# Block merges of a gated delta recurrence done for four heads at once, and gate sums spread from split rows

## The diff under test

Before, each head has matmuls of its own in a merge: 20 float32 matmuls for a visit. After it the blocks of four heads (at 32) or of two heads (at 64) lie one below the other on the 128 rows, with zeros beside them, and a merge takes 8 matmuls. The blocks are brought into this layout by more and smaller loads: 32 a tile and direction where there were 11. TensorE's result for the early half is turned by VectorE, and ScalarE copies the late half into the next operand and into the full W. In the pieces the sum of log gates is made once in rows, split into a high and a low part, and spread over a piece by one wide matmul for a latent piece (one head, four tiles) or six for a context piece (two tiles, two heads), where each head had a float32 matmul and a mask matmul.

```diff
+        B5, V5, B6, V6 = ([m.sb(f"{x}{d}", [P, 2, 2, P]) for d in DIRS] for x in ("a_off32_", "w_second", "a_off64_", "w_late"))
+        W5 = [[m.sb(f"w_full{d}{i}", [P, HEADS, P]) for i in range(2)] for d in DIRS]
         k_, v_, att = ([m.sb(f"{x}{d}", [P, HEADS, P]) for d in DIRS] for x in ("k_tile", "v_tile", "att_tile"))
         S = m.sb("state", [P, 4, Q, P])
-        P5s = [m.sb(f"product32_{i}", [P, Q, P]) for i in range(2)]
-        T6, P6s = ([m.sb(f"{x}{i}", [P, Q, HALF]) for i in range(2)] for x in ("t_early", "product64_"))
-        W5, new4 = [m.sb(f"w_full{c}", [P, Q, P]) for c in range(4)], m.sb("new", [P, 4, Q, P])
...
+        FIRST_DMAS, LATE_DMAS = 2 * (1 + 2 * Q), 2 * 5 + BLOCKS
+
+        CTX_GROUPS = HEADS * CT // Q
+        GROUPED = [[(t, 2 * n + s) for t in range(CT) for s in range(2)] for n in range(CTX_GROUPS)]
+        GROUPED += [[(t, h) for t in range(CT, NT)] for h in range(HEADS)]
+        PIECES = [(n, d) for n in range(len(GROUPED)) for d in DIRS]
+        LAT0 = 2 * CTX_GROUPS
...
-                    for dst, src in ((Td[d], T_dram[u][d]), (Wd[d], W_dram[u][d])):
-                        for b in range(BLOCKS):
-                            p0 = (b * nt + t - t0) * HEADS
-                            sp.dma_start(dst[span(b), :, span(b)], src[p0:p0 + HEADS].rearrange("h (j i) -> j h i", j=BLK)).then_inc(in_loaded[d], 16)
-                    for a, b in OFF[d]:
-                        sp.dma_start(B5[d][span(a), :, span(b)], A_dram[d][span(a), t, :, span(b)]).then_inc(in_loaded[d], 16)
-                    sp.dma_start(B6[d][EARLY[d]], A_dram[d][EARLY[d], t, :, LATE[d]]).then_inc(in_loaded[d], 16)
...
+                    for p, (a, b) in enumerate(OFF[d]):
+                        sp.dma_start(T5[d][:, :, p], T_dram[u][d][row(a)].rearrange("(q h) (j i) -> (h j) q i", q=2, j=BLK)).then_inc(first_loaded[d], 16)
+                        off = A_dram[d][span(a), t, :, span(b)].rearrange("j (q h) i -> j q h i", q=2)
+                        for h in range(Q):
+                            sp.dma_start(B5[d][span(h), :, p, span(h)], off[:, :, h]).then_inc(first_loaded[d], 16)
+                            sp.dma_start(V5[d][span(h), :, p, span(h)], by_group(W_dram[u][d][row(b)])[:, :, h]).then_inc(first_loaded[d], 16)
...
+                    off = A_dram[d][EARLY[d], t, :, LATE[d]].rearrange("j (q r s) i -> j q r s i", q=2, r=2)
+                    for s in range(2):
+                        for b in early_pair(d):
+                            sp.dma_start(T6[d][stacked(s, b), :, :, within(b)], by_two(T_dram[u][d][row(b)])[:, :, :, s]).then_inc(late_loaded[d], 16)
+                        half = slice(s * HALF, (s + 1) * HALF)
+                        sp.dma_start(B6[d][half, :, :, half], off[:, :, :, s]).then_inc(late_loaded[d], 16)
+                        for b in late_pair(d):
+                            sp.dma_start(V6[d][stacked(s, b), :, :, stacked(s, b)], by_two(W_dram[u][d][row(b)])[:, :, :, s]).then_inc(late_loaded[d], 16)
+                    for b in range(BLOCKS):
+                        sp.dma_start(W5[d][g % 2][span(b), :, span(b)], W_dram[u][d][row(b)].rearrange("h (j i) -> j h i", j=BLK)).then_inc(late_loaded[d], 16)
 
                 def load_v(g, d):
...
+                def sum_rows(part):
+                    for t in (range(CT), range(CT, NT))[part]:
+                        at = t * P if part == 0 else (t - CT) * P
+                        for d in DIRS:
+                            last = mm(bank[7 - part][:, :, :].rearrange("p a b -> p (a b)")[d * BLK:d * BLK + HEADS, at:at + P],
+                                      tok[:, t, Q_G, d * HEADS:(d + 1) * HEADS], per["until"][d], start=True, stop=True)
+                    last.then_inc(rows_summed, 1)
...
                 def rowsum(i):
...
-                    for h in range(Q):
-                        mm(psG[i % 2][:, h], rounded[:, 0].bitcast(F32R), rounded[:, 1 + d].bitcast(F32R), start=True, stop=False)
-                        last = mm(psG[i % 2][:, h], col(Q_G, d, t, q * Q + h).broadcast_to([P, P]), per["until"][d], start=False, stop=True)
+                        pe.wait_ge(rows_ready, 1)
+                    if i == LAT0:
+                        pe.wait_ge(rows_ready, 2)
+                    g = psG[i % 2][:, :, :]
+                    spread = lambda k, h: pick[:, k, d, h:h + 1].broadcast_to([P, P]).bitcast(F32R)
+                    mm(g, rounded[:, 0].bitcast(F32R), rounded[:, 1 + d].unsqueeze(1).broadcast_to([P, Q, P]).bitcast(F32R), start=True, stop=False)
+                    if i >= LAT0:
+                        last = mm(g, spread(0, n - CTX_GROUPS), cum_rows[:, CTX:].bitcast(F32R), start=False, stop=True)
+                    else:
+                        for s in range(2):
+                            mm(g[:, s:Q:2], spread(0, 2 * n + s), cum_rows[:, 0:CTX].bitcast(F32R), start=False, stop=False)
+                        for s, (t, h) in enumerate(GROUPED[n]):
+                            last = mm(g[:, s], cum_rows[:, t * P:(t + 1) * P].bitcast(F32R), spread(1, h), start=False, stop=(s == Q - 1))
                     last.then_inc(rowsums, 1)
...
                 def product32(y):
                     g, c, d, t = at_of(y)
-                    pe.wait_ge(in_loaded[d], 16 * IN_DMAS * (g + 1))
+                    pe.wait_ge(first_loaded[d], 16 * FIRST_DMAS * (g + 1))
                     if y == 1:
                         pe.wait_ge(decays, len(PIECES))
-                    elif y:
-                        pe.wait_ge(w_ready, y if y >= 4 else y - 1)
-                    for h in range(Q):
-                        last = mm(merge_bank(y)[0][:, h], B5[d][:, HEAD[c].start + h], Td[d][:, HEAD[c].start + h], start=True, stop=True)
+                    for p in range(2):
+                        last = mm(merge_bank(y, 0)[:, p * BLK:(p + 1) * BLK], B5[d][:, c % 2, p], T5[d][:, c % 2, p], start=True, stop=True)
                     last.then_inc(p5, 1)
...
                 def merge32(y):
                     g, c, d, t = at_of(y)
-                    h0, er = HEAD[c].start, EARLY[d]
-                    flat = merge_bank(y)[0][er].rearrange("p a b -> p (a b)")
                     pe.wait_ge(e5, y + 1)
-                    for h in range(Q):
-                        last = mm(flat[:, h * HALF:(h + 1) * HALF], Wd[d][er, h0 + h, er], P5s[y % 2][er, h, er], start=True, stop=True)
-                    last.then_inc(x1, 1)
-                    for h in range(Q):
-                        last = mm(merge_bank(y)[1][:, h], P5s[y % 2][:, h], Wd[d][:, h0 + h], start=True, stop=True)
+                    if y >= 2:
+                        pe.wait_ge(w_ready, y if y >= 4 else y - 1)
+                    for p in range(2):
+                        at = p * WIN + HALF - OFF[d][p][0] * BLK
+                        last = mm(merge_bank(y, 1)[:, X2], P5s[y % 2][:, at:at + P], V5[d][:, c % 2, p], start=(p == 0), stop=(p == 1))
                     last.then_inc(x2, 1)
...
                 def product64(y):
                     g, c, d, t = at_of(y)
-                    h0, er, lr = HEAD[c].start, EARLY[d], LATE[d]
-                    flat = merge_bank(y)[0][lr].rearrange("p a b -> p (a b)")
+                    pe.wait_ge(late_loaded[d], 16 * LATE_DMAS * (g + 1))
                     pe.wait_ge(t6, y + 1)
-                    for h in range(Q):
-                        last = mm(flat[:, h * HALF:(h + 1) * HALF], B6[d][er, h0 + h], T6[y % 2][er, h], start=True, stop=True)
+                    for r in range(2):
+                        last = mm(merge_bank(y, 0)[:, r * HALF:(r + 1) * HALF], B6[d][:, c % 2, r], T6[d][:, c % 2, r], start=True, stop=True)
                     last.then_inc(p6, 1)
...
                 def merge64(y):
                     g, c, d, t = at_of(y)
-                    er, lr = EARLY[d], LATE[d]
-                    flat = merge_bank(y)[0][er].rearrange("p a b -> p (a b)")
                     pe.wait_ge(e6, y + 1)
                     pe.wait_ge(w5, y + 1)
-                    for h in range(Q):
-                        last = mm(flat[:, (Q + h) * HALF:(Q + h + 1) * HALF], P6s[y % 2][lr, h], W5[c][lr, h, lr], start=True, stop=True)
+                    pe.wait_ge(v6, y + 1)
+                    for r in range(2):
+                        at = r * WIN + HALF - EARLY[d].start
+                        last = mm(merge_bank(y, 1)[:, X26][:, r * P:(r + 1) * P], P6s[y % 2][:, at:at + P], V6[d][:, c % 2, r], start=True, stop=True)
                     last.then_inc(x26, 1)
...
-                    for h in range(Q):
-                        last = nc.scalar.activation(dec[i % 2][:, h], psG[i % 2][:, h], ACT.Exp, bias=col(Q_NCUM, d, t, q * Q + h))
+                    if i < LAT0:
+                        last = nc.scalar.activation(dec[i % 2][:, :, :], psG[i % 2][:, :, :], ACT.Exp)
+                    else:
+                        for s, (t, h) in enumerate(GROUPED[n]):
```

(163 more changed lines are left out.)

19 lines of the change are left out of this document (5 added, 14 removed).

## The computation

```python
gcum = jnp.cumsum(g, axis=-1)
decay = jnp.where(incl, jnp.exp(jnp.where(incl, gcum[..., :, None] - gcum[..., None, :], 0.0)), 0.0)
a_low = jnp.where(strict, jnp.einsum('bhnid,bhnjd->bhnij', k_beta, k) * decay, 0.0)
lmat = a_low + jnp.eye(CHUNK)
sol = triangular_solve(lmat, [v_beta, k_beta * exp(gcum)])
att = jnp.einsum('bhnid,bhnjd->bhnij', q, k) * decay
def step(S, inp):                                   # one tile after the other
    v_new = u_n - w_n @ S
    o_n = qd_n @ S + att_n @ v_new
    return S * gt_n + kt_n.T @ v_new, o_n
```

## Baseline

| what | value |
|---|---|
| time, median of 3 | 2388.25 us |
| span of the profiled execution | 2386.3 us |
| TensorE busy / weight loads busy | 2222.3 us (93%) / 1481.3 us (62%) |
| VectorE / ScalarE / GpSimd busy | 1028.9 / 627.1 / 238.1 us |
| DMA, mean rate | 242 GB/s, 198768 packets, 66968 of them under 512 B |

### One profiled run, no edit

The page is one execution under the profiler, slowest core; times in us unless marked ns, Lnnn a source line. Parts: engine busy times, 40 slices in busy tenths (PEclk is TensorE's granted clock), DMA queues, the critical chain, the costliest instruction groups (busy, mean ns, idle before and its releaser), DMA issues. The chain is left out here.

```text
span 2386.3 us, 31464 instructions
## 1 busy us (share of the span) xinstructions
PE 2222.3 (93%) x12076; PEld 1481.3 (62%) x12076; DVE 1028.9 (43%) x1846; ACT 627.1 (26%) x1306; POOL 238.1 (10%) x287
## 2 busy tenths in 40 slices
PE   5999999899887999999999999998999989999999
PEld 3888678689874444343434343433677778787777
DVE  3789536646663121212011111111865674665555
ACT  4443324343431111010101010100443441333431
POOL 5323345600020000000000000000000000000000
PEclk9999999899997999999999999999999999999999
DMA  6125666554447999999999999999322114322131
GB/s 242 54 60 169 208 230 213 159 155 124 148 159 320 426 427 426 427 427 428 427 427 428 427 428 427 428 427 383 126 89 71 36 31 182 130 89 71 54 142 53
DMA packets 198768, 577.37 MB, mean 242 GB/s; under 512 B 66968, under 2 KB 101761, under 8 KB 148609
## 3 DMA queue, kind: packets, MB, share of 16 engines
q1 hardware_dynamic: 190488, 562.61, 60.7%
q0 software_dynamic: 2496, 8.40, 1.1%
q10 hardware_dynamic: 5673, 4.83, 0.6%
HBM read 543.29 MB, written 32.51 MB: 241 GB/s over the span
## 5 line engine op out<-in xcount | busy, mean ns | idle before, releaser
L1861 PE MATMUL ps_gate_up<-expert_ring,pair_columns 128*64 128x512 f32 x1024 | 456.2, 598 | 43.4 <-DMA expert_ring<-in_moe_w_up_dram 36.1
L1862 PE MATMUL ps_gate_up<-expert_ring,pair_columns 128*64 128x512 f32 x1024 | 457.2, 599 | 0.0
L1861 PEld LDWEIGHTS ps_gate_up<-expert_ring,pair_columns 128*64 128x64 f32 x1024 | 135.9, 138 | 324.3 <-issue 321.9
L120 PE MATMUL second_bank<-stream_high,columns_high 128*128 128x512 f32 x640 | 260.1, 406 | 9.4 <-PEq L92 5.4
L2173 DVE TENSOR_TENSOR hidden_tokens<-silu_gate,ps_gate_up 64x512 f32<-64x512 f32 x64 | 42.3, 690 | 492.0 <-ACT silu_gate L2051 491.5
L122 PE MATMUL second_bank<-stream_high,columns_low 128*128 128x512 f32 x640 | 251.7, 393 | 0.0
L121 PE MATMUL second_bank<-stream_low,columns_high 128*128 128x512 f32 x640 | 251.2, 393 | 0.0
L1848 PE MATMUL ps_down<-expert_ring,hidden_columns 128*64 128x512 f32 x512 | 226.8, 595 | 0.1
L1849 PE MATMUL ps_down<-expert_ring,hidden_columns 128*64 128x512 f32 x512 | 226.8, 595 | 0.0
L1848 PEld LDWEIGHTS ps_down<-expert_ring,hidden_columns 128*64 128x64 f32 x512 | 67.4, 137 | 130.4 <-issue 125.3
L120 PEld LDWEIGHTS second_bank<-stream_high,columns_high 128*128 128x128 f32 x640 | 121.4, 190 | 40.0 <-issue 13.8
(11 more groups left out here) (534 smaller groups left out, 3794.3 us busy)
## 6 DMA issues: line engine op xcount, KB each, us to landing
expert_ring<-in_moe_w_gate_dram SPq DMA_DIRECT2D x128, 1024.0 KB, 25.5
expert_ring<-in_moe_w_up_dram SPq DMA_DIRECT2D x128, 1024.0 KB, 26.2
expert_ring<-in_moe_w_down_dram SPq DMA_DIRECT2D x128, 1024.0 KB, 25.7
win_ring<-in_gdn_w_in_dram SPq DMA_DIRECT2D x16, 1024.0 KB, 7.6
late_mod_ring<-in_w_mod_dram SPq DMA_DIRECT2D x16, 1024.0 KB, 5.8
stream_raw<-in_w_in_even_dram SPq DMA_DIRECT2D x16, 1024.0 KB, 5.6
stream_raw<-in_w_in_odd_dram SPq DMA_DIRECT2D x16, 1024.0 KB, 5.1
stream_raw<-in_w_ple_gate_dram SPq DMA_DIRECT2D x8, 1024.0 KB, 10.9
```

The lines of the kernel that those rows point to most:

```text
L120: nc.tensor.matmul(out, sh, mh, start=start, stop=False)
L1861: mm(psA[LO, c], xe[:, e, k], ex.gate_up[s0][:, j, cols], start=(k == 0), stop=(k == KC - 1))
L1862: last = mm(psA[HI, c], xe[:, e, k], ex.gate_up[s1][:, j, cols], start=(k == 0), stop=(k == KC - 1))
```

## Timing with the edit

Slower: a run takes 1.9% more time than it did.

The changed kernel takes 2435.64 us (median of 4 runs, 2433.99 to 2437.21), against 2390.18 us before on the same chip: ratio 1.0191, 95% interval 1.0178 to 1.0203, some 45 us slower.

The account below looks back on a forecast made before the run. The prediction took TensorE to bound the main loop: 10.2 us less a step, 51 us over five steps, half counted, about 26; pieces' small gain offset by split rows. It forecast 2362 us, range 2338 to 2392.

Parts of the forecast that it names:

- about half of the 51 us, 26 us, reaches the end: Main loop: of 51 us less TensorE work over five steps with merges, about 26 us was counted as shortening the kernel.
- TensorE bounds the loop, and the change takes 10 us a step from it: Main loop: TensorE is the limit; merges go from 160 to 64 records a step, at 106 ns 10.2 us less.
- The strongest way to be slower: a quarter of 2.1 us for each load, 34 us a step, some 2400 us: Loop loads: 64 small loads a step in one queue make k late, about 2400 us; slower was given 0.13.
- the 24 us that the sum gave TensorE for a step: Main loop: a step of state and merges falls on TensorE from about 34 us to 24.
- The pieces gain next to nothing: Pieces: VectorE's 2.05 us for a latent piece stays, TensorE spent about 2.2; split rows cost some 4 us at the start.

## Afterwards

### Why the prediction was wrong

**The main cause.** The changed kernel is 45 us slower because SyncE has to issue 64 operand loads a tile step instead of 22, and each issue occupies its queue for about 0.47 us, for loads of 0.5 KB and of 512 KB alike. With v, k and att that is 70 issues a step, 33 us at this price and 37 us as measured in a late step (single issues of the real loads run up to 1.3 us), more than the 26 to 29 us that a step takes without the later operand loads. The loads of k stand behind the operand loads in the one queue, come late, and ScalarE and with it TensorE wait for them, 7.5 us in a late step; in the first two steps TensorE waits for the operand loads themselves. With the operand loads dropped after the first tile the kernel took 2371.69 us, against 2435.64; with the same number of loads of 0.5 KB in their place it took 2426.28; and the kernel before with 21 such loads added to each tile and direction from the second on went from 2390.37 to 2425.85 us.

**The step that failed: "about half of the 51 us, 26 us, reaches the end."** The sum looked at TensorE, ScalarE and VectorE for the next limit and put the queue that issues the loads at nothing. With the operand loads dropped after the first tile the five steps took 139.6 us instead of 166.2, 26.6 us gained; in the changed kernel, with the loads, they took 197.5 us. So what the compute engines could gain was forecast well, and that it would reach the end was wrong. The match of 26 and 26.6 is partly luck: the half was a guess, and in the run without the loads TensorE's busy time in the five steps fell by 41 us, not 51, of which 27 shortened the steps.

**"TensorE bounds the loop, and the change takes 10 us a step from it."** Right for the kernel before, where TensorE was busy for all 34.6 us of a late step, and right in the count of matmuls: of 323 records a late step 226 were left. The size was somewhat high. At 106 ns, the mean of all records, 10.2 us were to go; without the operand loads TensorE was busy 25.9 us a late step, 8.7 less, so a record that went was worth 90 ns. In the whole run of the changed kernel its busy time fell by 37 us.

**"The strongest way to be slower: a quarter of 2.1 us for each load, 34 us a step, some 2400 us."** This was the mechanism, and in the late steps its size: 64 operand loads took the queue 34.2 us, 0.53 us each with the longer ones among them. That a quarter of the time to landing hits this is luck, for loads of 0.5 KB and of 512 KB land after 1.7 and 4.8 us and mostly take the queue the same 0.47 to 0.49 us. The way was given too small a chance, 13%. The trace of before holds the price: four 32 KB loads stand there in 1.8 to 1.9 us, about 0.47 us each, so 70 issues are 33 us, well over the 24 us that the sum gave TensorE for a step; and as SyncE waited 85 us of 160 us in the loop, its 120 issues there had at most 75 us, 0.62 us each. The time given for it was too low as well, since it left out the first two steps, which have the least compute and lost most: they took 43.5 and 42.2 us instead of 32.6 and 30.6 us, and in them SyncE also waits 14.5 us for two stores, for which it had had slack before.

**What was not in the sum: the start of the loop.** The first merges wait for the first tile's 64 loads, which come one direction after the other through the same queue. VectorE works through these merges in the middle of its block inverses and stood there for 13.7 and 7.3 us; the loop began 13.3 us late. With later loads dropped it still began 9.0 us late.

**"The pieces gain next to nothing."** Right for the end, but not in its reason, a VectorE that needs 2.05 us for a latent piece while the split rows cost 4 us at the start. The first piece came 3.0 us later in the changed kernel, but a latent piece then took 1.63 us where it had taken 2.23, since VectorE's instructions overlap (four of 343 ns stand in 1.12 us), and the last piece ended 5.3 us earlier (403.2 instead of 408.5 us). With this part alone it ended 4.4 us earlier and the loop began 2.2 us earlier, but nothing of that was left at the loop's last step, and the kernel took 2388.75 us against 2390.37, a ratio of 0.9993 (0.9983 to 1.0003).

The Trainium skill has this case in "Perfetto Trace Analysis", section "What 'DMA-bound' means": a kernel can be bound by the issuing engine's sequencer, and its track is then solid with DMA slices. The trace agrees: SyncE waits for 22 us of 210 and issues loads in the rest. The section goes on that large descriptors are what matters there; the runs differ, for issues of rows of 16 bytes cost the queue about the same, 0.48 us, as loads of 32 KB, and it is mostly their number that counted. "DMA: Bandwidth & Descriptors" in the Trainium skill, section "Issuing engines are not separate DMA queues", says that the time to initiate a DMA is usually small beside the DMA itself; here it is a quarter of it for a small load, 0.47 us against 1.9 us from issue to landing, and since issues of one queue follow one another while transfers overlap, it was the issues that added up.

What stays open: why some issues of the real loads are longer, which makes at least part of the 9.4 us between the changed kernel and the one with the tiny loads; and whether the gain of the merges, 26.6 us without any later operand loads, can be had with the operands loaded in fewer pieces or through another queue, which was not tried.

### What to carry to other kernels

Count the load instructions that a change adds to each queue and price them at what the trace shows for one issue, beside the work of the compute engines: a layout that halves the matmuls can cost more in issues than it saves. Read the slack of a queue from its own waits; a queue that waits half of its time, as here 85 of 160 us, has room for about twice its issues at most, and here they went from 28 to 70 a step while the step was to become shorter. Where one queue holds all loads in one order, a crowd of small loads can hold up a large one that the critical path needs.

### What the runs showed of the hardware

The time from one issue to the next on SyncE's queue hardly depends on the size of the load: 0.46 to 0.53 us on average in the groups of 0.5 KB loads on 32 rows, 0.47 to 0.48 us for most loads of 8 to 32 KB, and 0.47 to 0.49 us for 512 KB of k, v or att. Dearer were the loads of 64-wide blocks: 0.62 us for those of 64 KB and 0.56 us for those of 16 KB that bring the late blocks. Single issues of 8, 32 and 64 KB took 1.1 to 1.3 us at times.

TensorE's granted clock was 0.83 on average in the stretches of the loop in which it stood still for 7 to 8.5 us, and 1.00 in the stretches between them. From 609.6 to 612.4 us, right behind such a stand, it was 0.50, the lower of its two levels (1.2 GHz), and eight records of the solve took 1.91 us; from 614 to 618 us it was 1.00 again, and eight took 1.06 us. Over the five steps TensorE was busy for 135.1 us in the changed kernel and for 118.5 us without the later operand loads, with the same matmuls.
